# Transposes of bo by DMA, state scaled by two engines, y in halves: one change to a hybrid decoder layer

**Trace summary.** How to read it: one execution, slowest core, us unless ns; L and a number is a source line. 1 busy time by engine, 2 the same in 40 slices (tenths; PEclk the granted TensorE clock), 3 DMA queues, 4 the chain that set the end, 5 groups by cost and what they waited for, 6 DMA issues and landing times.

```text
span 534.0 us, 13499 instructions; the slowest of 8 cores (531.1 to 534.0 us)
## 1 busy us (share of the span) xinstructions
PE 508.3 (95%) x5092; PEld 339.9 (64%) x5092; DVE 283.2 (53%) x578; ACT 293.0 (55%) x567; POOL 257.2 (48%) x268
## 2 busy tenths in 40 slices
PE   1899979999999999999999999999999999999995
PEld 0377545788446658476766748576675857676572
DVE  4647367353224547365564746556473745646453
ACT  2664542756441655646565565657565564656471
POOL 5492272446622644626264462735455363636441
PEclk9989998999999999999999999999999999999998
DMA  8999999982252322222232222223223213313011
GB/s 160 206 172 165 183 173 171 188 148 83 80 176 91 98 63 88 33 80 81 62 108 61 91 58 73 60 71 100 60 90 80 65 48 69 100 21 103 8 41 41
DMA packets 42081, 51.39 MB, mean 96 GB/s; under 512 B 31201, under 2 KB 31329, under 8 KB 42018
## 3 DMA queue, kind: packets, MB, share of 16 engines
q1 hardware_dynamic: 36546, 31.74, 21.1%
q0 software_dynamic: 4896, 18.38, 20.2%
q10 hardware_dynamic: 576, 0.40, 0.3%
HBM read 51.73 MB, written 8.39 MB: 113 GB/s over the span
## 4 chain that ended last, share of the span: by engine, by line
PE 88%; DVE 3%; DMA 3%; POOL 2%; issue 2%; ACT 1%; DVEq 0%; POOLq 0%; ACTq 0%
PE pb L391 31%; PE pb L380 28%; PE po L492 19%; DMA wreg<-x 3%; PE pb L437 2%; PE po L453 1%; PE pb L467 1%; PE po L456 1%; PE pb L426 1%; POOL Sb L1151 1%; DVE St L907 1%; DVE t L975 1%; PE pb L504 1%; PE pb L508 1%; ACT t L746 1%
## 5 line engine op out<-in xcount | busy, mean ns | idle before, releaser
L380 PE MATMUL pb<-wi_v,hT 128*128 128x512 bf16 x256 | 61.4, 393 | 0.4 <-DMA wi_v<-w_in 0.4
L380 PE MATMUL pb<-wi_av,hT 128*128 128x512 bf16 x256 | 59.6, 386 | 1.8 <-DVE bo L918 1.8
L391 PE MATMUL pb<-hT,wi_au 128*128 128x128 bf16 x1024 | 59.9, 219 | 0.0
L391 PE MATMUL pb<-hT,wi_ag 128*128 128x128 bf16 x1024 | 59.8, 219 | 0.0
L391 PEld LDWEIGHTS pb<-hT,wi_au 128*128 128x128 bf16 x1024 | 58.2, 98 | 2.1 <-issue 1.1
L380 PE MATMUL pb<-wi_bg,hT 128*128 128x512 bf16 x256 | 58.2, 379 | 0.3 <-DVE St L907 0.3
L391 PEld LDWEIGHTS pb<-hT,wi_ag 128*128 128x128 bf16 x1024 | 58.3, 98 | 0.3
L1179 POOL TENSOR_TENSOR xr<-xr,t 128x1024 f32<-128x1024 f32 x15 | 35.3, 2351 | 38.1 <-DVE t L975 38.1
L1142 POOL TENSOR_TENSOR edk<-cs 128x256 f32<-128x256 f32 (+1 forms) x44 | 41.1, 964 | 24.4 <-DVE cs L874 24.4
L1151 POOL TENSOR_SCALAR Sb<-St,EX 128x256 bf16<-128x256 f32 x64 | 29.8, 484 | 45.3 <-DVE St L907 24.1
L1165 POOL TENSOR_TENSOR usg<-usg,t 128x1024 f32<-128x1024 f32 x13 | 30.7, 2359 | 33.4 <-DVE t L947 33.4
(11 more groups left out here) (191 smaller groups left out, 953.6 us busy)
## 6 DMA issues: line engine op xcount, KB each, us to landing
xr<-x SPq DMA_DIRECT2D x16, 512.0 KB, 3.9
out<-xr SPq DMA_DIRECT2D x15, 512.0 KB, 2.7
xn<-x SPq DMA_DIRECT2D x12, 512.0 KB, 4.4
wreg<-w_out POOLq DMA_DIRECT2D x2, 2048.0 KB, 27.5
wi_v<-w_in POOLq DMA_DIRECT2D x2, 1024.0 KB, 20.0
wi_bg<-w_in POOLq DMA_DIRECT2D x2, 1024.0 KB, 30.7
wi_av<-w_in POOLq DMA_DIRECT2D x2, 1024.0 KB, 35.8
wi_au<-w_in POOLq DMA_DIRECT2D x2, 1024.0 KB, 44.6
```

The costliest lines, as they stand in the source:

```text
L380: ins = te.matmul(pt[:, :], lhsT=hT[:, c, :], rhs=wi[what][:, c, :], start=(c == 0), stop=(c == 7))
L391: ins = te.matmul(pt[:, j * 128:(j + 1) * 128], lhsT=wi[what][:, c, j * 128:(j + 1) * 128], rhs=hT[:, c, :], start=(c == 0), stop=(c == 7))
```

**Starting point.**

| | before |
|---|---|
| median of 3 runs | 534.92 us (534.5 to 535.74) |
| the profiled execution's own time, its span | 535.07 us, 534.0 us |
| spans of the 8 cores | 531.1 to 534.0 us |
| TensorE matmul busy | 508.3 us (95%) |
| VectorE, ScalarE, GpSimd busy | 283.2, 293.0, 257.2 us |
| TensorE busy, 0 to 20 us / 59 to 80 us / 80 to 93 us | 6.53 / 18.28 / 12.39 us |
| TensorE busy, 130 to 171 us / 171 to 505 us / 522 to 534 us | 39.47 / 333.94 / 6.52 us |
| DMA engines' busy share, 59 to 80 us / 80 to 93 us | 1.03 / 1.04 |

**Task.**

```python
h = rmsnorm(x, pre_g)
a_u, a_v, a_gate, b_q, b_k, b_v, b_gate, b_lr = split(h @ w_in)
# A: chunks of 128 tokens, 8 groups of 128 channels
sp = einsum('gts,bnsgc->bntgc', tril(w_s), layernorm(gelu(a_v))) + b_s
a_out = gelu(a_u) * sp * silu(a_gate)
# B: 4 heads, dk = 128, dv = 256, state S_t = diag(a_t) S_(t-1) + k_t v_t^T
log_a = log_sigmoid(b_lr @ w_a2 + b_a2) / 16
o = gla_chunked(b_q, b_k, b_v, log_a)
b_out = rmsnorm(o, per head) * silu(b_gate)
out = x + rmsnorm(concat([a_out, b_out]) @ w_out, post_g)
```

**Patch.**

- The bo of tiles 0 to 3 is written to two buffers in turn (bo for tiles 0 and 2, hb for tiles 1 and 3) and transposed by DMA from the SP queue. VectorE scales the transposed tiles later, in the gMLP stage. What writes these buffers next waits for the transposes.
- b_s is spread over the partitions at the start of the program, and two fills on GpSimd move ahead.
- The scaled state of tiles 1 to 3 is made in two parts: heads 0 and 1 by GpSimd, which takes the root for o first, heads 2 and 3 by ScalarE.
- w_s is masked once, after the last of the four roots, and then cast to bf16.
- The squares of y of tiles 0 to 3 are taken in halves as each half of the product ends.
- In the last tile bo is transposed before ag1, and the output begins with the half that reads it.

```diff
-        uses += [("bg0", t)] + ([("boT", t - 2)] if t > 1 else []) + [("bg1", t)]
+        uses += [("bg0", t), ("bg1", t)]
         uses += [("o0", t), ("o1", t)] if t in (0, 2) else []
         uses += [("kv0", t), ("kv1", t)]
-    uses += [("av0", 0), ("boT", G - 2), ("av1", 0), ("Q", 0), ("au0", 0), ("boT", G - 1), ("Q", 1), ("au1", 0)]
+    uses += [("av0", 0), ("av1", 0), ("au0", 0), ("Q", 0), ("au1", 0), ("Q", 1)]
...
-    narrow = (uses.index(("bg0", 0)), uses.index(("av0", 0)))
+    narrow = (uses.index(("bg0", 0)), uses.index(("au0", 0)))
...
+    bo_ = [hb if t in (1, 3) else bo for t in range(ntiles)]
...
         sy.wait_ge(ld_w["bg1"], 16)
         sy.dma_start(out=flat(wTf), in_=w_s[:, :]).then_inc(ld_wT, 16)
+        for t in range(G):
+            sy.wait_ge(s_bo, t + 1)
+            sy.dma_start_transpose(out=boT_[t], in_=bo_[t][:, :]).then_inc(ld_boT_first[t], 16)
         sy.wait_ge(s_Q, 2)
+        sy.wait_ge(s_wTb, 1)
         sy.wait_ge(ld_w["ag1"], 16)
         load_xn(G)
...
+            if t == 0:
+                te.wait_ge(s_wTb, 1)
...
+            if 0 < t < G:
+                te.wait_ge(s_Sb2, t)
...
+                if hh == 0 and t < G:
+                    ins.then_inc(s_y0, 1)
...
-            transposed_bo(t)
             py = [claim(f"y{hh}", t) for hh in range(2)]
-            for c0 in (0, 4):
-                te.wait_ge((s_al0, s_al1)[c0 // 4], 1)
-                for hh in range(2):
-                    for fc in range(c0, c0 + 4):
-                        te.matmul(py[hh][:, :], lhsT=aoT_[t][:, fc, :], rhs=wo[:, hh, fc, :], start=(fc == 0), stop=False, skip_group_check=True)
             te.wait_ge(s_boT, t + 1)
             for hh in range(2):
                 for fc in range(8, 16):
-                    ins = te.matmul(py[hh][:, :], lhsT=boT_[t][:, fc - 8, :], rhs=wo[:, hh, fc, :], start=False, stop=(fc == 15), skip_group_check=True)
+                    te.matmul(py[hh][:, :], lhsT=boT_[t][:, fc - 8, :], rhs=wo[:, hh, fc, :], start=(fc == 8), stop=False, skip_group_check=True)
+            te.wait_ge(s_al0, 1)
+            te.wait_ge(s_al1, 1)
+            for hh in range(2):
+                for fc in range(0, 8):
+                    ins = te.matmul(py[hh][:, :], lhsT=aoT_[t][:, fc, :], rhs=wo[:, hh, fc, :], start=False, stop=(fc == 7), skip_group_check=True)
                 ins.then_inc(done(f"y{hh}", t), 1)
...
+        spread_b_s(0)
         te.wait_ge(s_ident, 1)
         transposed_h(0)
+        spread_b_s(1)
...
         for t in range(G):
             by_token("bg0", t)
-            if t > 1:
-                transposed_bo(t - 2)
             by_token("bg1", t)
             attend(t)
         by_token("av0", 0)
-        transposed_bo(G - 2)
         by_token("av1", 0)
+        by_feature("au0", 0)
         constant_part(0)
-        by_feature("au0", 0)
-        transposed_bo(G - 1)
+        by_feature("au1", 0)
         constant_part(1)
-        by_feature("au1", 0)
...
         by_feature("ag0", t)
+        transposed_bo(t)
         by_feature("ag1", t)
-        last_output(ntiles - 1)
...
+            if t == 0:
+                se.wait_ge(ld_boT_first[2], 16)
             se.activation(out=vn[:, :], in_=vg[:, :], func=AF.Identity, scale=stat[:, 11:12], bias=stat[:, 12:13]).then_inc(s_vn, 1)
...
+        def scaled_state_heads_2_3(t):
+
+            se.wait_ge(s_St, 4 * t)
+            for h in (2, 3):
+                ins = se.activation(out=Sb[:, h, :], in_=St[:, h, :], func=AF.Identity, scale=EX_[t][:, h, 0:1])
+            ins.then_inc(s_Sb2, 1)
...
+        def square_y_halves(t):
+
+            se.wait_ge(s_y0, t + 1)
+            if t == 0:
+                se.wait_ge(s_u1, G)
+            else:
+                se.wait_ge(s_out, t)
+            se.activation(out=t2[:, 0:512], in_=po[:, 0:512], func=AF.Square, accum_out=stat[:, 35:36]).then_inc(s_ssh, 1)
+            se.wait_ge(s_y, t + 1)
+            se.activation(out=t2[:, 512:1024], in_=po[:, 512:1024], func=AF.Square, accum_out=stat[:, 32:33]).then_inc(s_ssy, 1)
...
+        copy_b_s(0)
         copy_lr(0)
+        copy_b_s(1)
...
         for t in range(G):
             silu_b(t)
             square_o(t)
+            if t + 1 < G:
+                scaled_state_heads_2_3(t + 1)
         gelu_v(0)
         gelu_u(0)
         norm_v(0)
@@ -800,21 +827,23 @@
             norm_v(t)
             silu_a(t - 1)
             if t == 1:
+                se.wait_ge(ld_boT_first[1], 16)
+                se.wait_ge(ld_boT_first[3], 16)
                 square_x(G)
...
+            if t in (2, 3):
+                ve.wait_ge(ld_boT_first[t - 2], 16)
             for h in range(4):
-                ins = ve.scalar_tensor_tensor(out=bo[:, h * 256:(h + 1) * 256], in0=o_of(t, h), scalar=stat[:, 24 + h:25 + h],
+                ins = ve.scalar_tensor_tensor(out=bo_[t][:, h * 256:(h + 1) * 256], in0=o_of(t, h), scalar=stat[:, 24 + h:25 + h],
                                               in1=sgB_[t][:, h * 256:(h + 1) * 256], op0=ALU.mult, op1=ALU.mult)
             ins.then_inc(s_bo, 1)
 
         def take_boT(t):
-            if G <= t < ntiles - 1:
-                ve.wait_ge(ld_boT, 16 * (t - G + 1))
+            if t < ntiles - 1:
+                if t < G:
+                    ve.wait_ge(ld_boT_first[t], 16)
+                else:
+                    ve.wait_ge(ld_boT, 16 * (t - G + 1))
                 pbtb = boT_[t]
             else:
                 pbtb = filled(ve, "boT", t)[:, :].bitcast(BF16).rearrange("p (c t) -> p c t", c=8)
@@ -970,17 +1006,25 @@
             ve.wait_ge(s_ssy, t + 1)
             ve.tensor_scalar(out=stat[:, 33:34], in0=stat[:, 32:33], scalar1=1.0 / D, scalar2=EPS, op0=ALU.mult, op1=ALU.add).then_inc(s_msy, 1)
 
+        def mean_y_halves(t):
+
+            ve.wait_ge(s_ssh, t + 1)
+            ve.tensor_scalar(out=stat[:, 36:37], in0=stat[:, 35:36], scalar1=1.0 / D, scalar2=EPS, op0=ALU.mult, op1=ALU.add).then_inc(s_mh, 1)
+            ve.wait_ge(s_mh, t + 1)
+            ve.wait_ge(s_ssy, t + 1)
+            ve.tensor_scalar(out=stat[:, 33:34], in0=stat[:, 32:33], scalar1=1.0 / D, scalar2=stat[:, 36:37], op0=ALU.mult, op1=ALU.add).then_inc(s_msy, 1)
...
         for t in range(G):
             update_state(t)
             mean_o(t)
-            if t > 0:
-                take_boT(t - 1)
             normed_o(t)
+        stats_v(0)
         ve.wait_ge(ld_lnb, 16)
         ve.wait_ge(s_Bs, 2)
         add_constant_part(0)
-        take_boT(G - 1)
         add_constant_part(1)
-        stats_v(0)
+        take_boT(0)
...
+            take_boT(t)
...
         normed_o(t)
+        take_boT(t)
         ve.wait_ge(s_u1, t + 1)
         ve.wait_ge(s_sgT, 2 * t + 1)
         ve.tensor_tensor(out=aoT_[t][:, 0:4, :], in0=uT_[t][:, 0:4, :], in1=sgT[:, 0:4, :], op=ALU.mult).then_inc(s_al0, 1)
-        take_boT(t)
...
-            for h in range(4):
+            for h in range(2 if 0 < t < G else 4):
                 ins = ge.tensor_scalar(out=Sb[:, h, :], in0=St[:, h, :], scalar1=EX_[t][:, h, 0:1], scalar2=1.0, op0=ALU.mult, op1=ALU.mult)
             ins.then_inc(s_Sb, 1)
...
+        ge.memset(scT[:, :], 0.0).then_inc(s_poolfill, 1)
+        ge.memset(St[:, :, :], 0.0).then_inc(s_poolfill, 1)
...
         scaled_state(0)
         for t in range(G):
+            root_o(t)
             if t + 1 < G:
                 scaled_state(t + 1)
-            root_o(t)
-            if t == 1:
-                ge.wait_ge(ld_wT, 16)
-                ge.tensor_tensor(out=wTb[:, :, :], in0=wTf[:, :, :], in1=tril, op=ALU.mult)
-            if t == 2:
-                ge.tensor_tensor(out=wTf[:, :, :], in0=wTf[:, :, :], in1=tril, op=ALU.mult).then_inc(s_wTf, 1)
+        ge.wait_ge(ld_wT, 16)
+        ge.tensor_tensor(out=wTf[:, :, :], in0=wTf[:, :, :], in1=tril, op=ALU.mult).then_inc(s_wTf, 1)
         ge.wait_ge(s_St, 4 * G)
         for hh in range(2):
             ge.dma_start(out=wo[:, hh, :, :].rearrange("p c n -> p (c n)"), in_=w_out[:, hh * 8192:(hh + 1) * 8192], max_dma_last_dim=8192).then_inc(ld_wo[hh], 16)
         root_v(0)
+        ge.wait_ge(s_wTf, 1)
+        ge.tensor_copy(out=flat(wTb), in_=flat(wTf)).then_inc(s_wTb, 1)
```

More of the change, by code:

```diff
@@ L56, in list_of_uses @@
     uses = []
-    uses += [("hT", 0), ("lr", 0), ("hT", 1), ("gl", 0), ("lr", 1), ("v0", 0), ("gl", 1), ("v0", 1)]
-    uses += [("hT", 2), ("Bs", 0), ("hT", 3), ("Bs", 1), ("lr", 2), ("v0", 2), ("gl", 2), ("lr", 3), ("v0", 3), ("gl", 3)]
+    uses += [("Bs", 0), ("hT", 0), ("Bs", 1), ("lr", 0), ("hT", 1), ("gl", 0), ("lr", 1), ("v0", 0), ("gl", 1), ("v0", 1)]
+    uses += [("hT", 2), ("hT", 3), ("lr", 2), ("v0", 2), ("gl", 2), ("lr", 3), ("v0", 3), ("gl", 3)]
     uses += [("q", 0), ("q", 1), ("q", 2), ("q", 3), ("k", 0), ("k", 1), ("kdT", 0), ("sc", 0), ("k", 2), ("v1", 0), ("kdT", 1), ("sc", 1),
@@ L78, in list_of_uses @@
     uses += [("v0", t), ("v1", t), ("av0", t), ("av1", t), ("q", t), ("k", t), ("sc", t), ("sp0", t), ("sp1", t)]
```

(45 more changed lines are left out.)

**Estimate beforehand.** TensorE was taken to bound the kernel up to 130 us, a loop of small steps between 60 and 93 us. About 11 us of savings against late transposes made about +9 us: 543 us, range 525 to 549 us.

**Outcome.** Run time went up by 2.1%.

| | before | after |
|---|---|---|
| median of 4 runs each | 535.33 us (534.5 to 536.43) | 546.71 us (545.66 to 547.02) |
| ratio after / before | | 1.0208, 95% interval 1.0184 to 1.0232 |
| profiled execution: time, span of its slowest core | 535.07, 534.0 us | 547.02, 546.0 us |
| TensorE busy | 508.3 us | 508.5 us |
| first spatial matmuls begin | 99.00 us | 112.88 us |

The kernel became 2.1% slower. All of it is lost before the first spatial matmuls; behind them a little is won back (13.9 us late at the first spatial matmuls and at the first output, 12.7 us behind the fourth output, 12.0 us at the end). TensorE is busy as long as before, so it waited.

What follows compares the result with a forecast made beforehand.

Steps and rivals of the forecast that it cites:

- Late transposes: Four DMA transposes issued while weights fill the DMA engines: 14 to 25 us each, against 3.1 us for an undisturbed one.
- One behind the other: The four transposes land in sequence, holding tile 2's normed o, tile 3's, the first normed v and tile 4's square.
- The prediction's 9 us: Before the gMLP stage's spatial matmuls: the first of them were put some 9 us later than in the kernel before.
- the 2 to 3 us on ScalarE: Further delay on ScalarE, 2 to 3 us, added to the later start of the first spatial matmuls.
- The gain that was said to wait behind the transposes: Sum of all savings, about 11 us, if the new transposes land in time.
- 526 us with quick ones: Strongest way to the other side: a transpose lands within 10 us, giving about 526 us; faster had chance 0.37.
- The prediction's terms: Transposes about 0.5 us each, stall 3.5, loop 1.2 a turn, early b_s and fills 1.5, y 0.4 a wait, end 0.8.
- the early start: Early b_s and fills, said to give about 1.5 us.
- the three turns of the state loop: Loop of small steps around TensorE, between 60 and 93 us: some 1.2 us removed in each of three turns.
- nearly all of the sum is kept: If a transpose passes the weights in a few turns, nearly all of the about 11 us stays as gain.
- the 2.0 us for the transposes that TensorE keeps there: Four sets of transposes removed from TensorE, about 0.5 us each.
- The last two terms, y in halves and the end: Halves of y save about 0.4 us in each of three waits; the reordered end saves 0.8 us.

**Why the prediction was right, and where it missed.**

**The main cause.** bo of tiles 0 to 3 was given to DMA transposes while the weights filled the DMA engines. There a transpose of 256 KB took 29.5 us instead of 3.1 us, and VectorE, which writes tile 2 into tile 0's buffer, waited 22.6 us for it; TensorE stood 17.6 us. With TensorE's transposes put back and all else of the change kept, the kernel took 532.7 us against 546.7 us: the DMA transposes cost 14.0 us, and the rest of the change gained 2.6 us.

**Late transposes: right in kind, sized too low.** The prediction priced a transpose by its number of small packets, at the spacing of three small vector loads beside the weights (over 3 us for each 128 packets), and estimated 14 to 25 us. That spacing, 2.8 to 3.5 us, gives 21 to 26 us for its 945 packets; the 14 us follow from no row. Measured were 29.5 and 25.4 us in the changed kernel, and 30.7 us for a transpose that nobody waited for, issued at 21 us into the kernel before. That last one landed 40 us before the input projection's last weight, so a transpose does not simply wait for the weights to end, although in the changed kernel the first landed as the last weight did (93.38 and 93.35 us).

The count of packets is what matters. Four transposes added 4,224 packets (40,770 against 36,546 on the queue), 66 for each of 16 engines and transpose. A plain copy of the same bytes in 2 KB rows has 9 for each engine (576 packets more for four copies), and took 8.8 us; cut into 256 B pieces, with as many packets as a transpose, 27.3 us. From 9 to 66 packets the time grew by 18.5 us for the copy and 20.7 us for the transpose, 0.32 to 0.36 us a packet. The packets of each queue in the changed kernel, from 68 to 88 us (packets, MB, share of 16 engines' time; q0 carries the weights, q1 the SP queue's transposes), show what the rest of that time went to:

```profile
q0 software_dynamic: 866, 3.34, 96.0%
q1 hardware_dynamic: 883, 0.23, 8.7%
```

For each small packet about one weight packet passed, and a weight packet held its engine for 0.355 us (96.0% of 16 engines for 20 us, over 866 packets). The counts were as even beside the transpose that nobody waited for (1,018 and 1,013 from 26 to 50 us) and beside the copy in 256 B pieces (864 and 833 from 68 to 88 us). The Trainium skill (DMA: Bandwidth & Descriptors, Queues, rings and completion order) says that each engine goes round its queues and changes only between packets, a packet being some 9 to 17 descriptors as a rule. The even counts agree with turns; how many pieces pass in one turn they do not show.

**"One behind the other": missed.** The prediction had the four transposes follow each other at full price: the second would hold the normed o of tile 3, the third the first normed v, and the fourth the square of tile 4's x, the last two for 2 to 3 us more on ScalarE. The third and fourth landed in 3.0 and 7.5 us and held nothing. The stall had moved the traffic: w_out is asked for only behind tile 3's state update, which was itself late (100.2 us instead of 83.2 us), so there were no weights beside the third transpose. The second landed 0.9 us after the first and cost nothing more: from 88 to 96 us the weights ran out (75 packets) and 1,229 packets of the SP queue passed.

**The size of the delay: 13.9 us at the first spatial matmuls, where 9 us was said.** The prediction's 9 us is worked out from no row. The way from tile 0's av to those matmuls grew from 18.4 to 38.8 us, by 20.4 us, and av began 6.5 us earlier. The pieces: 17.6 us of stall; 1.66 us for the mask of w_s, which GpSimd now does behind the late root for tile 3's o; and the clock. TensorE's granted clock was 1.00 from 76 to 80 us, when it fell idle, 0.52 from 80 to 84 us and 0.50 from 84 to 104 us, its lower level of 1.2 GHz. Thirty-two au matmuls took 3.57 us there and the next thirty-two 2.54 us (1.79 us before), the first constant part 2.05 us (0.86 us before): 3.7 us in all. Against this stand 2.7 us of slow av and of transposes that are gone. That leaves 20.2 of the 20.4 us. Not foreseen were the late mask and the clock; the 2 to 3 us on ScalarE that did not come made up for part of it, so it was by luck that the total (12.0 us later in the profiled spans, about 9 us forecast) came nearer than its terms.

**The gain that was said to wait behind the transposes, about 11 us, and 526 us with quick ones: too large.** The prediction's terms add up to 12.6 us, not 11. With plain copies in place of the transposes, which landed in 8.6 to 9.0 us, the kernel took 533.5 us; with TensorE's transposes 532.7 us, where before took 535.3 us. In the attention stage the early start and the loop did most of what was said: av of tile 0 began 6.5 us earlier in the changed kernel. But the three turns of the state loop gave 2.7 us and not 3.6 us: from the state's matmuls of tile 0 to those of tile 3 it took 17.7 us before and 15.1 us after, as the first of the turns took only 4.8 us already. The failed step is "nearly all of the sum is kept": the load of tile 4's x was left out of it. That load waits for the input projection's last weight: with TensorE's transposes it went out at 92.1 us and took 11.4 us beside w_out, and ScalarE stood 6.4 us on it, ahead of a gelu that TensorE needed. With that one wait taken away, and TensorE transposing, the kernel took 526.9 us, 8.0 us below before. Without the 2.0 us for the transposes that TensorE keeps there, the terms add up to 10.6 us; so 8.0 of them were there, and 5.8 of the 8.0 hung on that load. The last two terms, y in halves and the end, were sized rightly, at 2.0 us together: 13.9 us behind at the first output and 12.0 us at the end make 1.9 us.

**What to carry to other kernels.**

Price a DMA beside a bulk load by its number of packets, not by its bytes or by its time when alone: here 66 small packets for each engine took 25 to 31 us beside weights and 3 us without them. Before work goes from a busy engine to the DMA, look at what else is in flight at that time and at who will wait on the buffer. And when a stage is shortened, follow the next stage's loads back to what releases them: a load tied to the last weight kept its time, and 5.8 us of the gain were lost to it.

**What the runs showed of the hardware that was not expected.**

- The issue of a DMA can itself block its queue's engine. The second transpose's issue took 18.87 us on SP, with the first still in flight, against 1.23 us for the third, with nothing ahead of it. For a transpose put into the kernel before, right behind the load of w_s, it took 7.87 us. That an issue goes out only as the packets ahead of it drain fits these rows, but is inferred.
- A transpose beside weights is not slow because it transposes: in 256 B pieces a plain copy of the same bytes took 27.3 us, a transpose 29.5 us. The Trainium skill (Advanced Engine Details and Errata, X-Bar Transpose (TRN2)) says transposes are as fast as regular DMAs. These runs agree only for a copy in equally small pieces; in rows of 2 KB the copy took 8.8 us.
- A transpose that nobody waited for, put into the stretch of the kernel before in which the weights are loaded, did not lengthen it: issued at 52.7 us it left the time at 0.9988 of before, issued at 21 us at 1.0001, with intervals that hold 1.
